# RWKV scan: both the growth matrix and its transpose come from TensorE, and VectorE masks the transpose in PSUM

## The chip, the cores and the metric

The kernel runs on one core of one Trainium2 chip. The time is that of one launch on the device, in microseconds. Three runs of the kernel before took 2248.98 to 2252.11 us, with a median of 2251.27 us.

## The reference

One trunk layer of a diffusion backbone: 256 latent tokens and 256 context tokens of width 2048 go through a shared input projection, two token mixers (RWKV-7 and gated linear attention), a gated merge and a SwiGLU feed-forward layer. The change lies in the RWKV-7 mixer. For each of 16 heads and two directions it runs this recurrence over a state of 64 x 64, first over the context and then, from the state reached, over the latent tokens:

```
def step(s, inp):
    w_t, k_t, v_t, kk_t, a_t = inp[:5]
    sa = jnp.einsum('bhvk,bhk->bhv', s, kk_t)
    s = (s * w_t[:, :, None, :] - sa[..., None] * (kk_t * a_t)[:, :, None, :]
         + v_t[..., None] * k_t[:, :, None, :])
    if not want_out:
        return s, None
    return s, jnp.einsum('bhvk,bhk->bhv', s, inp[5])
```

## The kernel before

The scan works in chunks of 64 tokens. The 512 tokens make eight chunks in each direction, so there are 16 half-chunks, forward (`f`) and backward (`b`) in turn; four chunks of each direction are context, four are latent. All 16 heads go together: a tile of 128 partitions x 512 columns holds 16 blocks of 64 x 64. A product over all heads is a set of 16 matmuls of 64 x 64 in float32, and the profile lists two matmul records for each, 32 for a set.

Within a chunk the recurrence becomes the inverse of a triangular 64 x 64 matrix, I minus the masked scores of decayed keys (`ldr`, `q12`). The inverse grows from the diagonal in five levels, each doubling the size of the blocks that are already inverted, and a last product joins the two halves. A level multiplies the matrix so far (`first`, then `grown`) with a masked `step`, which is taken from the transpose of that matrix. TensorE contracts over partitions, so one of the two factors must be held transposed.

Before the change the chain of a level is: TensorE makes the product (`grow`, line 1694) in one of the PSUM tiles `pa` and `pb`, in turn by level; VectorE transposes the 64 x 64 blocks out of PSUM into `turned` (line 1463) and multiplies them with the mask of the level into `step` (line 1465); ScalarE copies the product itself to `grown` (line 1577), after VectorE has read it; TensorE starts the next level. The first level takes `first`, which VectorE writes with a predicated copy out of the scores (line 1479), and transposes like the others. After the fifth level `close` transposes one quarter of the matrix into `cross` (line 1499), and `inverse` joins the halves.

The function `run` writes out the order of all engines. Round n of its loop holds three half-chunks at once: the scores and preparation of half-chunk n, the five levels of half-chunk n - 1, and the right-hand side, solution, output and state of half-chunk n - 2. Every engine walks the same list and executes what it has of it, in order; semaphores do the rest. SyncE loads the next chunk's inputs (`ldr`, `kkv`, `rc`) when their tiles come free. All of this is unrolled: the scan's TensorE code is one straight line.

Of the kernel before, what the change touches and what calls it, by code (L numbers as in the profile page):

```python
# [20 lines left out]
P = 128  # L21
# [5 lines left out]
C = 64  # L27
# [1200 lines left out]
def phase_rwkv_scan(nc, A, out, env, y_sum, yb, raw):  # L1228
# [13 lines left out]
    with ExitStack() as st:  # L1242
        masks = alloc(st, "masks", [P, 2, 3 + GROW, C])
# [16 lines left out]
        turned = pair_of("turned", [U8, C])  # L1260
        step = pair_of("step", [U8, C])
# [64 lines left out]
        def level(d, l):  # L1326
            return (pb if l % 2 else pa)[d]
# [16 lines left out]
        def run(step):  # L1344
# [5 lines left out]
            for n in range(len(HALVES) + 2):  # L1350
# [29 lines left out]
                go("open", now)  # L1380
# [7 lines left out]
        with nc.Block() as block:  # L1388
# [27 lines left out]
            def _(dve):  # L1416
# [5 lines left out]
                for h in range(2):  # L1422
                    own = eye[HEAD[h], HEAD[h]]
                    dve.tensor_scalar(half_eye[HEAD[h]], own.unsqueeze(1).broadcast_to([C, U8, C]), 0.5, None, ALU.mult).then_inc(sm("init", 0), 1)
                    for t in cross + first:
                        dve.tensor_copy(t[HEAD[h]], own.unsqueeze(1).broadcast_to([C, U8, C])).then_inc(sm("init", 0), 1)
# [3 lines left out]
                dve.wait_ge(sm("init", 0), 16)  # L1430
# [62 lines left out]
                def close(c, d):  # L1493
                    low, high = (32, 0) if d else (0, 32)
                    dve.wait_ge(sm("grown", d), c * GROW + GROW)
# [7 lines left out]
                def open_(c, d):  # L1503
                    dve.wait_ge(sm("first", d), c + 1)
                    if c:
                        dve.wait_ge(sm("step", d), c * GROW)
                    turn(c, d, 0, first[d][:])
# [17 lines left out]
                def output(c, d):  # L1525
                    if not adds(c):
# [6 lines left out]
                         close=close, open=open_, inverse=inverse, state=state, output=output))  # L1533

            @block.scalar
            def _(act):
                act.wait_ge(sm("init", 0), 16)
# [43 lines left out]
                def close(c, d):  # L1581
                    act.wait_ge(sm("level", d), c * GROW + GROW)
                    act.activation(quads(grown[d][:]), narrow(level(d, GROW - 1)), ACT.Copy).then_inc(sm("grown", d), 1)
# [22 lines left out]
            def _(pe):  # L1606
                gates.multiply(pe, 0, KT)
                pe.wait_ge(sm("init", 0), 16)
# [19 lines left out]
                def scores1(c, d):  # L1628
# [11 lines left out]
                    for j, h in UNITS:  # L1640
                        last = pe.matmul(by_token(pb[d], j, h), feat(q12[d][:, :, 0, :], j, h), feat(ldr[d][:, 1], j, h),
                                         start=True, stop=True)
                    last.then_inc(sm("n", d), 1)

                def scores2(c, d):
# [9 lines left out]
                    if latent(c):  # L1655
                        pe.wait_ge(sm("first", d), c + 1)
# [12 lines left out]
                def tokens(c, d):  # L1669
                    pe.wait_ge(sm("in_kkv", d), c * 16 + 16)  # L1670
                    pe.wait_ge(sm("first", d), c + 1)
# [1230 lines left out]
```

## Time and profile before

| what | value |
|---|---|
| median of three runs | 2251.27 us |
| profiled execution | 2254.09 us, span 2252.2 us |
| TensorE busy | 2045.4 us, 91% of the span |
| VectorE busy | 1363.5 us, 61% |
| ScalarE busy | 789.7 us, 35% |
| mean granted TensorE clock | 0.951 |
| scan, from 984.0 to 1286.7 us | 302.7 us: TensorE 213.27, VectorE 234.78, ScalarE 116.33 us busy |

The span runs from the first to the last instruction on the core. Shares of busy time are averages over stages with different limits. The scan is the one stage in which TensorE is far from filled, and in which VectorE is busier than TensorE.

### The profile page before, as it was taken

The page shows a single profiled execution, that of the slowest core. Times are in us where ns is not written, and L with a number is a line of the kernel's source. Part 1 is how long each engine was busy: PE and PEld are TensorE (multiplying, and loading weights), DVE is VectorE, ACT ScalarE, POOL GpSimd, SP SyncE. Part 2 cuts the span into 40 slices and gives each one's busy share as a digit, 9 for nine tenths or more (in the row PEclk, how much of TensorE's full clock was granted, in tenths as well). Part 3 has the DMA queues.
Part 4 walks back from the last instruction along what each step waited for, and adds up shares of the span by engine and source line. Part 5 has one row for each costly group of instructions (what it writes and reads, how often), then busy time and mean ns, then how long its engine had stood idle before and what let it go on. Part 6 is the DMA issues. An engine that isn't in the chain of part 4 may idle for free. (4 is left out here: it accounts for less than half of the span.)

```text
span 2252.2 us, 38698 instructions
## 1 busy us (share of the span) xinstructions
PE 2045.4 (91%) x16787; PEld 1684.7 (75%) x16787; DVE 1363.5 (61%) x1287; ACT 789.7 (35%) x858; POOL 275.8 (12%) x135
## 2 busy tenths in 40 slices
PE   7679999999899989966666799989999999999997
PEld 3268888888589867656666688778888888888886
DVE  3465666665438447768877778466565656554444
ACT  1231111113162225524433365344443434333333
POOL 0242213124105214401000020000000000000000
PEclk9589999999899999988999999999999999999998
DMA  9978888886353378986444187545555555555552
GB/s 334 348 272 327 314 308 305 311 310 181 106 155 103 85 210 260 302 189 171 85 85 87 46 192 260 210 132 179 194 187 194 187 187 186 186 199 193 188 200 97
DMA packets 406151, 454.17 MB, mean 202 GB/s; under 512 B 107550, under 2 KB 356750, under 8 KB 388734
## 3 DMA queue, kind: packets, MB, share of 16 engines
q1 hardware_dynamic: 398400, 441.04, 61.3%
q10 hardware_dynamic: 7614, 11.10, 1.3%
q8 instruction: 110, 1.80, 0.3%
q14 instruction: 27, 0.22, 0.0%
HBM read 413.89 MB, written 38.22 MB: 201 GB/s over the span
## 5 line engine op out<-in xcount | busy, mean ns | idle before, releaser
L215 DVE TENSOR_TENSOR f_w_lo<-t_w_raw,f_w_hi 128x2048 fp32r<-128x2048 f32 x132 | 302.5, 2291 | 307.7 <-ACT f_w_hi L209 307.7
L270 PE MATMUL pf<-h,f_w_hi 128*128 128x512 f32 x1320 | 463.9, 395 | 0.0
L209 ACT ACTIVATE f_w_hi<-t_w_raw 128x2048 fp32r<-128x2048 f32 x132 | 253.4, 1920 | 446.3 <-PE pf L270 283.5
L269 PE MATMUL pf<-h,f_w_lo 128*128 128x256 f32 x1320 | 367.4, 278 | 0.3 <-DVE h L2586 0.3
L270 PEld LDWEIGHTS pf<-h,f_w_hi 128*128 128x128 f32 x1320 | 247.6, 188 | 54.3
L269 PEld LDWEIGHTS pf<-h,f_w_lo 128*128 128x128 f32 x1320 | 248.3, 188 | 4.6 <-DVE h L2586 0.6
L209 ACT ACTIVATE p_w_hi<-h_w_raw 128x2048 fp32r<-128x2048 f32 (+1 forms) x52 | 96.4, 1903 | 340.6 <-DVE stage L726 252.1
L261 PE MATMUL p_in<-h,p_w_lo 128*128 128x512 f32 (+1 forms) x512 | 199.3, 389 | 0.0
L259 PE MATMUL p_in<-h,p_w_hi 128*128 128x512 f32 (+1 forms) x512 | 199.3, 389 | 0.0
L260 PE MATMUL p_in<-h,p_w_hi 128*128 128x512 f32 (+1 forms) x512 | 199.2, 389 | 0.0
L2782 PE MATMUL d_out<-f_w_hi,hid 128*128 128x512 f32 x704 | 178.8, 394 | 6.1 <-DVE f_w_lo L215 6.1
L858 DVE SCALAR_TENSOR_TENSOR late_acc<-h_of_x,siluc,late_acc 128x2048 f32<-128x2048 f32 x60 | 160.6, 2676 | 38.7 <-DMA h_of_x<-in_ada_w 37.1
L215 POOL TENSOR_TENSOR p_w_lo<-h_w_raw,p_w_hi 128x2048 fp32r<-128x2048 f32 (+1 forms) x26 | 123.5, 4752 | 314.3 <-ACT p_w_hi L209 314.3
L2782 PEld LDWEIGHTS d_out<-f_w_hi,hid 128*128 128x128 f32 x704 | 133.7, 190 | 34.9 <-DVE f_w_lo L215 6.9
L904 PE MATMUL po<-h_of_x,gate_w 128*128 128x256 f32 x576 | 132.5, 388 | 2.6 <-DMA gate_w<-in_w_in 1.0
L904 PEld LDWEIGHTS po<-h_of_x,gate_w 128*128 128x128 f32 x576 | 110.6, 195 | 19.7 <-issue 2.5
L261 PEld LDWEIGHTS p_in<-h,p_w_lo 128*128 128x128 f32 (+1 forms) x512 | 95.7, 187 | 20.5
L260 PEld LDWEIGHTS p_in<-h,p_w_hi 128*128 128x128 f32 (+1 forms) x512 | 95.7, 187 | 20.4
L259 PEld LDWEIGHTS p_in<-h,p_w_hi 128*128 128x128 f32 (+1 forms) x512 | 95.7, 187 | 20.4
L270 PE MATMUL p_in<-h,p_w_hi 128*128 128x512 f32 x300 | 108.7, 404 | 0.0
L215 DVE TENSOR_TENSOR m_w_lo<-t_w_raw,h 128x2048 fp32r<-128x2048 f32 x32 | 74.7, 2344 | 45.5 <-ACT h L209 45.4
L904 PE MATMUL r_pg<-h_of_x,gate_w 128*128 128x256 f32 x384 | 90.6, 394 | 11.1 <-PEq L101 6.9
(417 smaller groups left out, 3371.1 us busy)
## 6 DMA issues: line engine op xcount, KB each, us to landing
h_of_x<-in_ada_w SPq DMA_DIRECT2D x64, 1024.0 KB, 5.0
h_w_raw<-in_w_in SPq DMA_DIRECT2D x51, 1024.0 KB, 7.3
t_w_raw<-in_ffn_w_gate SPq DMA_DIRECT2D x44, 1024.0 KB, 5.1
t_w_raw<-in_ffn_w_up SPq DMA_DIRECT2D x44, 1024.0 KB, 5.1
t_w_raw<-in_ffn_w_down SPq DMA_DIRECT2D x44, 1024.0 KB, 4.9
h_w_raw<-in_ada_w SPq DMA_DIRECT2D x32, 1024.0 KB, 8.8
gate_w<-in_w_in SPq DMA_DIRECT2D x32, 1024.0 KB, 5.9
t_w_raw<-in_w_out SPq DMA_DIRECT2D x16, 1024.0 KB, 5.6
```

Of the source, the lines that this page charges most:

```text
L209: act.activation(self.hi[:, m % self.S, 0:w], self.raw[:, s, 0:w], ACT.Copy)\
L215: eng.tensor_tensor(self.lo[:, m % self.S, 0:w], self.raw[:, s, 0:w], b32(self.hi[:, m % self.S, 0:w]), ALU.subtract)\
L259: pe.matmul(o, wh, xh, start=first, stop=False)
L260: pe.matmul(o, wh, xl, start=False, stop=False)
L261: return pe.matmul(o, wl, xh, start=False, stop=last)
L269: pe.matmul(hi, wl, x[:, 0, k, :], start=False, stop=False)
L270: return pe.matmul(both, wh, x[:, :, k, :], start=False, stop=last)
L858: dve.scalar_tensor_tensor(out=acc, in0=self.raw[:, t % 2], scalar=scalar, in1=acc, op0=ALU.mult, op1=ALU.add).then_inc(self.used, 1)
L904: mm = pe.matmul(self.banks[t % nb][:, 0:SEQ], self.raw[:, t % 2, k * P:(k + 1) * P], self.hx[:, k, :], start=k == 0, stop=k == KT - 1)
L2782: return pe.matmul(pd[4 * b + c][:], hid[:, part, t, b * P:(b + 1) * P], v[:, t % 2, 512 * c:512 * c + 512], start=first, stop=stop)
```

## The change

Each level now makes two products with the same factors: the matrix in `pa` as before, and with the two factors exchanged its transpose in `pb`. VectorE masks the transpose straight out of `pb` into `step`, and ScalarE copies the matrix out of `pa` into `grown`. No level is transposed by VectorE. The scores are made twice as well, once with each order of the factors, and two predicated copies write `first` and `opening` (the first level's step). The fifth level's transpose is made only in the 32 columns of each block that `close` needs, and `close` masks them into `cross`. `step` has two tiles for each direction, used in turn. The mask table has one mask more.

```
...
-        turned = pair_of("turned", [U8, C])
-        step = pair_of("step", [U8, C])
+        opening = pair_of("opening", [U8, C])
+        steps = [pair_of(f"step{n}", [U8, C]) for n in range(2)]
...
-                go("open", now)
...
-                def turn(c, d, l, src):
-                    dve.transpose(turned[d][:], src).then_inc(sm("turned", d), 1)
-                    dve.wait_ge(sm("turned", d), c * GROW + (l + 1))
-                    dve.tensor_tensor(quads(step[d][:]), quads(turned[d][:]), mask(LEVEL + l, d), ALU.mult)\
+                def stage(c, d, l):
+                    dve.wait_ge(sm("back", d), c * GROW + l)
+                    dve.tensor_tensor(quads(step_of(d, l)[:]), narrow(pb[d]), mask(LEVEL + l, d), ALU.mult)\
                        .then_inc(sm("step", d), 1)
-                def stage(c, d, l):
-                    dve.wait_ge(sm("step", d), c * GROW + l)
-                    dve.wait_ge(sm("level", d), c * GROW + l)
-                    turn(c, d, l, narrow(level(d, l - 1)))
...
-                    dve.wait_ge(sm("n", d), c + 1)
-                    dve.copy_predicated(quads(first[d][:]), mask(LOWER, d).bitcast(mybir.dt.uint32), narrow(pb[d]))\
-                       .then_inc(sm("first", d), 1)
+                    dve.wait_ge(sm("nt", d), c + 1)
+                    dve.copy_predicated(quads(first[d][:]), mask(LOWER, d).bitcast(mybir.dt.uint32), narrow(pb[d]))
+                    dve.copy_predicated(quads(opening[d][:]), mask(LEVEL, d).bitcast(mybir.dt.uint32), narrow(pb[d], 1))\
+                       .then_inc(sm("step", d), 1)
...
-                    for h in range(2):
-                        dve.transpose(cross[d][64 * h + low:64 * h + low + 32, :, high:high + 32],
-                                      grown[d][64 * h + high:64 * h + high + 32, :, low:low + 32])\
-                           .then_inc(sm("cross", d), 1)
...
+                    dve.tensor_tensor(quads(cross[d][:])[:, :, :, at], narrow(pb[d])[:, :, :, at],
+                                      mask(LEVEL + GROW, d)[:, :, :, at], ALU.mult).then_inc(sm("cross", d), 1)
...
-                    act.wait_ge(sm("turned", d), c * GROW + (l + 1))
-                    act.activation(quads(grown[d][:]), narrow(level(d, l - 1)), ACT.Copy).then_inc(sm("grown", d), 1)
+                    act.wait_ge(sm("level", d), c * GROW + l)
+                    act.activation(quads(grown[d][:]), narrow(pa[d]), ACT.Copy).then_inc(sm("grown", d), 1)
...
+                    for j, h in UNITS:
+                        last = pe.matmul(by_token(pb[d], j, h, 1), feat(ldr[d][:, 1], j, h), feat(q12[d][:, :, 0, :], j, h),
                                          start=True, stop=True)
-                    last.then_inc(sm("n", d), 1)
+                    last.then_inc(sm("nt", d), 1)
...
                     src, of = (grown, held(l - 1)) if l else (first, tok)
+                    at = joined(d) if l == GROW - 1 else slice(0, C)
                     for j, h in UNITS:
-                        last = pe.matmul(placed(l)(level(d, l), j, h), of(step[d], j, h), of(src[d], j, h),
+                        last = pe.matmul(placed(l)(pb[d], j, h)[:, at], of(src[d], j, h), of(step_of(d, l), j, h)[:, at],
+                                         start=True, stop=True)
+                    last.then_inc(sm("back", d), 1)
+                    for j, h in UNITS:
+                        last = pe.matmul(placed(l)(pa[d], j, h), of(step_of(d, l), j, h), of(src[d], j, h),
                                          start=True, stop=True)
                     last.then_inc(sm("level", d), 1)
...
+                    pe.wait_ge(sm("cross", d), c + 1)
...
```

The waits move with this. The token transposes and the latent score set (`r1s`) now wait for the semaphore `step`, which the second predicated copy raises, where they waited for `first`. The first growth set waits for both flip copies, and the own part waits for `cross`, which reads the bank that the own part writes.

Three places show the new order. The first is TensorE's queue in a context round, from the first level of a half-chunk to the third; `S_f`, `rhs_f` and the like belong to the half-chunk before. Before the change:

```order
L1694 MATMUL pa<-first_b,step_b 64x64 x16
L1719 MATMUL pb<-S_f,q_f 64x64 x16
L1694 MATMUL pb<-grown_b,step_b 64x64 x16
L1726 MATMUL pa<-rhs_f,xt_f 64x64 x16
L1694 MATMUL pa<-grown_b,step_b 64x64 x16
```

TensorE in the same place of the changed kernel:

```order
L1686 MATMUL pb<-opening_b,first_b 64x64 x16
L1690 MATMUL pa<-first_b,opening_b 64x64 x16
L1716 MATMUL pb<-S_f,q_f 64x64 x16
L1686 MATMUL pb<-step_b,grown_b 64x64 x16
L1690 MATMUL pa<-grown_b,step_b 64x64 x16
L1723 MATMUL pa<-rhs_f,xt_f 64x64 x16
L1686 MATMUL pb<-step_b,grown_b 64x64 x16
L1690 MATMUL pa<-grown_b,step_b 64x64 x16
```

Each level has a set into `pb` ahead of its set into `pa`, so five sets of matmuls have become eight, and the order of the others is kept.

The second is TensorE's queue at the end of such a round, from the fourth level of one half-chunk to its join, with the scores of the next half-chunk and its three groups of transposes between. Before the change:

```order
L1694 MATMUL pb<-grown_b,step_b 64x64 x16
L1641 MATMUL pb<-ldr_f,q_f 64x64 x16
L1652 MATMUL pa<-q_f,ldr_f 64x64 x16
L1694 MATMUL pa<-grown_b,step_b 64x64 x16
L1666 MATMUL pb<-ident,kkv_f 128x128 x4
L1666 MATMUL pa<-ident,ldr_f 128x128 x4
L1666 MATMUL pb<-ident,ldr_f 128x128 x4
L1711 MATMUL pb<-vt_b,t2r_b 64x64 x16
L1703 MATMUL pa<-cross_b,grown_b 64x64 x16
```

TensorE there in the changed kernel, in the round whose growing half-chunk is forward:

```order
L1686 MATMUL pb<-step_f,grown_f 64x64 x16
L1690 MATMUL pa<-grown_f,step_f 64x64 x16
L1630 MATMUL pb<-ldr_b,q_b 64x64 x16
L1633 MATMUL pb<-q_b,ldr_b 64x64 x16
L1644 MATMUL pa<-q_b,ldr_b 64x64 x16
L1686 MATMUL pb<-step_f,grown_f 64x32 x16
L1690 MATMUL pa<-grown_f,step_f 64x64 x16
L1658 MATMUL pb<-ident,kkv_b 128x128 x4
L1658 MATMUL pa<-ident,ldr_b 128x128 x4
L1658 MATMUL pb<-ident,ldr_b 128x128 x4
L1708 MATMUL pb<-vt_f,t2r_f 64x64 x16
L1699 MATMUL pa<-cross_f,grown_f 64x64 x16
```

Three sets are added here: one for each of the two levels, and the transposed scores (line 1633).

The third is VectorE's queue over the end of a context round. Before the change, from the fourth level's transpose:

```order
L1463 STREAM_TRANSPOSE turned_b<-pb 128x512
L1465 TENSOR_TENSOR step_b<-turned_b,masks 128x512
L1479 COPY_PREDICATED first_f<-masks,pb 128x512
L1485 TENSOR_TENSOR t2r_f<-pa,masks 128x8x64
L1499 STREAM_TRANSPOSE cross_b<-grown_b 32x8x32 x2
L1463 STREAM_TRANSPOSE turned_f<-first_f 128x512
L1465 TENSOR_TENSOR step_f<-turned_f,masks 128x512
L1438 SCALAR_TENSOR_TENSOR b_b<-keep,ldr_b 128x512
L1511 SCALAR_TENSOR_TENSOR xt_b<-pa,half_eye 128x512
```

VectorE there in the changed kernel:

```order
L1466 TENSOR_TENSOR step_b<-pb,masks 128x512
L1475 COPY_PREDICATED first_f<-masks,pb 128x512
L1476 COPY_PREDICATED opening_f<-masks,pb 128x512
L1482 TENSOR_TENSOR t2r_f<-pa,masks 128x8x64
L1495 TENSOR_TENSOR cross_b<-pb,masks 128x8x32
L1440 SCALAR_TENSOR_TENSOR b_b<-keep,ldr_b 128x512
L1500 SCALAR_TENSOR_TENSOR xt_b<-pa,half_eye 128x512
```

All transposes are gone, a second predicated copy stands where the opening transpose and mask stood, and `cross` is one masked multiply.

## Rows read from the trace of the kernel before

**Rows 1.** The page: its head, and the third part's instruction queue.

```profile
span 2252.2 us, 38698 instructions
...
q8 instruction: 110, 1.80, 0.3%
```

**Rows 2.** Stages of the scan: us; PE, PEld, DVE, ACT, POOL busy; clock; DMA.

```profile
1074.50:1090.90 16.40, 11.29 (x419) 10.06 (x408) 13.64 (x21) 7.07 (x13) 0.00 (x0) 0.90 0.46 83
...
1165.00:1186.60 21.60, 14.53 (x576) 13.42 (x568) 15.74 (x23) 7.68 (x14) 0.00 (x0) 0.92 0.44 77
...
1249.60:1267.70 18.10, 13.02 (x568) 11.70 (x564) 15.10 (x23) 5.87 (x11) 0.00 (x0) 1.00 0.01 4
...
sum 302.70, PE 213.27 PEld 189.85 DVE 234.78 ACT 116.33 POOL 6.41; mean PE 15.23 PEld 13.56 DVE 16.77 ACT 8.31 POOL 0.46
```

**Rows 3.** TensorE's waits in the scan: total us, times, longest us.

```profile
PE pb L1694 <- DVE step_b L1465: 11.8, 10, 1.7
PE pb L1694 <- DVE step_f L1465: 10.4, 10, 1.7
PE pa L1694 <- issue: 8.2, 6, 2.8
PE pb L1694 <- issue: 7.8, 7, 2.0
PE pa L1694 <- DVE step_b L1465: 5.7, 7, 1.6
PE pa L1694 <- DVE step_f L1465: 5.0, 7, 1.6
```

**Rows 4.** Timeline of TensorE in a latent round: start, us, instructions, idle before.

```profile
1209.70 0.57 PE L1719 MATMUL pb<-S_b,q_b 64*64 64x64 f32 x21 [0.68 <-issue]
1210.51 0.69 PE L1694 MATMUL pb<-grown_f,step_f 64*64 64x64 f32 x32 [0.24 <-DVE step_f L1465]
1211.06 1.15 PE L1726 MATMUL pa<-rhs_b,xt_b 64*64 64x64 f32 x32
1212.02 1.13 PE L1734 MATMUL pb<-q_b,S_b 64*64 64x64 f32 x32
1213.00 0.44 PE L1694 MATMUL pa<-grown_f,step_f 64*64 64x64 f32 x10
1216.29 0.51 PE L1694 MATMUL pa<-grown_f,step_f 64*64 64x64 f32 x19 [2.85 <-issue]
...
1218.14 0.23 PE L1758 MATMUL pa<-vt_b,s2t_b 64*64 64x64 f32 x3
1219.69 0.28 PE L1760 MATMUL pa<-u_b,s1t_b 64*64 64x64 f32 x4 [1.32 <-issue]
```

**Rows 5.** DMA queues from 984 to 1286 us: packets, MB, share.

```profile
q8 instruction: 62, 1.02, 1.4%
```

**Rows 6.** DMA queues from 1253 to 1274 us, the only queue listed.

```profile
q8 instruction: 6, 0.10, 1.8%
```

**Rows 7.** DMA queues from 1208.5 to 1213.3 us, the only queue listed.

```profile
q1 hardware_dynamic: 4409, 1.12, 130.7%
```

**Rows 8.** DMA queues from 1213.3 to 1214.8 us, the instruction queue.

```profile
q8 instruction: 1, 0.02, 5.5%
```

**Rows 9.** Single lines of the scan: ns shortest/median/longest, first and last start.

```profile
L1463 DVE STREAM_TRANSPOSE turned_f<-pa x16: 704/717/718, 990.3 to 1255.0; 128x512 f32<-128x512 f32 x16
...
L1465 DVE TENSOR_TENSOR step_f<-turned_f,masks x40: 691/693/694, 987.0 to 1260.9; 128x512 f32<-128x512 f32 x40
...
L1479 DVE COPY_PREDICATED first_f<-masks,pb x8: 714/722/732, 985.0 to 1243.4; 128x512 f32<-128x512 uint32 x8
...
L1490 DVE TENSOR_TENSOR r_f<-pb,masks x4: 681/682/691, 1121.2 to 1245.1; 128x512 f32<-128x512 f32 x4
...
L1499 DVE STREAM_TRANSPOSE cross_f<-grown_f x16: 431/436/441, 1002.9 to 1264.9; 32x256 f32<-32x256 f32 x16
...
L1577 ACT ACTIVATE grown_f<-pa x16: 577/598/600, 991.1 to 1255.8; 128x512 f32<-128x512 f32 x16
```

More of the change, by code:

```diff
@@ L1324, in placed, with step_of, joined @@
             return by_token if l % 2 else by_feature
-        def level(d, l):
-            return (pb if l % 2 else pa)[d]
+        def step_of(d, l):
+            return steps[l % 2][d] if l else opening[d]
+        def joined(d):
+            return slice(0, C // 2) if d else slice(C // 2, C)
         LAST = NCH - 1
@@ L1424, in _ @@
                     dve.tensor_scalar(half_eye[HEAD[h]], own.unsqueeze(1).broadcast_to([C, U8, C]), 0.5, None, ALU.mult).then_inc(sm("init", 0), 1)
-                    for t in cross + first:
+                    for t in cross + first + opening:
                         dve.tensor_copy(t[HEAD[h]], own.unsqueeze(1).broadcast_to([C, U8, C])).then_inc(sm("init", 0), 1)
@@ L1493, in close @@
                 def close(c, d):
-                    low, high = (32, 0) if d else (0, 32)
-                    dve.wait_ge(sm("grown", d), c * GROW + GROW)
+                    at = joined(d)
+                    dve.wait_ge(sm("back", d), c * GROW + GROW)
                     if c:
                         dve.wait_ge(sm("k", d), c)
-                    for h in range(2):
-                        dve.transpose(cross[d][64 * h + low:64 * h + low + 32, :, high:high + 32],
-                                      grown[d][64 * h + high:64 * h + high + 32, :, low:low + 32])\
-                           .then_inc(sm("cross", d), 1)
[L1503 to L1507, printed above, removed]
+                    dve.tensor_tensor(quads(cross[d][:])[:, :, :, at], narrow(pb[d])[:, :, :, at],
+                                      mask(LEVEL + GROW, d)[:, :, :, at], ALU.mult).then_inc(sm("cross", d), 1)
                 def inverse(c, d):
@@ L1532, in _ @@
                 run(dict(prepare=prepare, prepare1=prepare1, prepare2=prepare2, prepare3=prepare3, stage=stage, scores1=scores1, scores2=scores2,
-                         close=close, open=open_, inverse=inverse, state=state, output=output))
+                         close=close, inverse=inverse, state=state, output=output))
             @block.scalar
             def _(act):
-                act.wait_ge(sm("init", 0), 16)
+                act.wait_ge(sm("init", 0), 20)
                 def prepare(c, d):
@@ L1582, in close @@
                     act.wait_ge(sm("level", d), c * GROW + GROW)
-                    act.activation(quads(grown[d][:]), narrow(level(d, GROW - 1)), ACT.Copy).then_inc(sm("grown", d), 1)
+                    act.activation(quads(grown[d][:]), narrow(pa[d]), ACT.Copy).then_inc(sm("grown", d), 1)
                 def rhs_copy(c, d):
@@ L1655, in scores2 @@
                     if latent(c):
-                        pe.wait_ge(sm("first", d), c + 1)
+                        pe.wait_ge(sm("step", d), c * GROW + 1)
                         for j, h in UNITS:
@@ L1670, in tokens @@
                     pe.wait_ge(sm("in_kkv", d), c * 16 + 16)
-                    pe.wait_ge(sm("first", d), c + 1)
+                    pe.wait_ge(sm("step", d), c * GROW + 1)
                     if latent(c):
@@ L1689, in grow @@
                         pe.wait_ge(sm("s1t", d), c + 1)
[L1690 removed]
                         pe.wait_ge(sm("s2t", d), c + 1)
                     src, of = (grown, held(l - 1)) if l else (first, tok)
+                    at = joined(d) if l == GROW - 1 else slice(0, C)
                     for j, h in UNITS:
[L1694 removed]
+                        last = pe.matmul(placed(l)(pb[d], j, h)[:, at], of(src[d], j, h), of(step_of(d, l), j, h)[:, at],
+                                         start=True, stop=True)
+                    last.then_inc(sm("back", d), 1)
+                    for j, h in UNITS:
+                        last = pe.matmul(placed(l)(pa[d], j, h), of(step_of(d, l), j, h), of(src[d], j, h),
                                          start=True, stop=True)
@@ L2849, in scan_masks @@
         m[:, d, 2] = i < t if d else i > t
-        for l in range(5):
-            m[:, d, 3 + l] = joins(i, t, l, d) | (i == t)
+        for l in range(6):
+            m[:, d, 3 + l] = joins(i, t, l, d) | (i == t) & (l > 0)
     return {"scan_masks": m}
```

13 lines of the change are left out of this document (6 added, 7 removed).

## The prediction

> **What bounds the kernel now.** I start from the page: a span of 2252.2 us and one queue that carries instructions [rows 1]. The change touches only the RWKV scan, so the next view is the table of stages. Its fourteen stretches cover the scan, 302.7 us. Three of them are single rounds of the loop: a context round (16.4 us), a latent round with its loads (21.6 us) and a latent round near the end, when nothing is left to load (18.1 us; the DMA share is 0.01 against 0.44) [rows 2]. No engine fills these rounds. VectorE is busy for 13.64 of 16.4 us, TensorE for 11.29. So a wait bounds the round, and the list of TensorE's waits must say which.
>
> It names two kinds [rows 3]. The growth products of line 1694 wait for VectorE's masked step, 11.8 + 10.4 + 5.7 + 5.0 = 32.9 us in all: that is the wait which the change attacks. Beside it stand waits put down to "issue", 8.2 and 7.8 us before line 1694 alone. "Issue" means that nothing in the program was waited for. What is it? The timeline of TensorE in a latent round answers [rows 4]. TensorE goes on at 1209.70 after such a gap, executes 21 + 3 x 32 + 10 = 127 matmul records, stops in the middle of a set of independent matmuls at 1213.44, and goes on 2.85 us later. The next page of records runs from 1216.29 to 1218.37, and then there is a gap again, until 1219.69. The gaps sit at a fixed number of records, whatever the code is: TensorE has run out of instructions.
>
> The DMA view, cut to small windows, agrees. In the whole scan the instruction queue moved 62 packets, 1.02 MB, or 16 KB each [rows 5]. By the counts in [rows 2] (419 matmul records in a context round, some 570 in a latent one) the sixteen half-chunks hold about 8 x 419 + 8 x 570 = 7,900 records, so a packet brings some 127 of them, which is the 127 of the timeline. From 1208.5 to 1213.3 the queues were busy with data and no instruction packet came [rows 7]; one came between 1213.3 and 1214.8 [rows 8], and TensorE went on at 1216.29. So TensorE has one further page at most at hand, asks late, and the packet stands behind the scan's data in the queues. In the quiet stretch from 1253 to 1274 six packets came in 21 us, 3.5 us each [rows 6]. A page whose code takes only 2.1 us (1216.29 to 1218.37) [rows 4] still costs about 3.5 us, and more while data is loading. I read the scan as paced by instruction pages wherever VectorE does not hold TensorE longer.
>
> **A rule weighed against this.** The rows show a stop of 2.85 us at a page's end [rows 4]. The Trainium skill, "Runtime: NRT & Kernel Launch", section "Instruction fetch mechanics", says that an engine's instructions come in blocks of 16 KiB, that the next block is fetched while the present one executes, and that the cost of crossing a block is mostly hidden. The block size agrees with the 62 packets of 1.02 MB; the hiding does not. By the rule the added matmuls would cost their execution alone; by the rows, a page's price for each 127 records.
>
> **The change, part by part.** *VectorE* loses per half-chunk five transposes of 0.71 us, one of five masked multiplies of 0.69 us and two narrow transposes of 0.44 us (lines 1463, 1465, 1499) [rows 9]. It gains one predicated copy of 0.72 us (as line 1479) and one masked multiply over half the columns. The four masked multiplies that stay now read PSUM; line 1490 is such a multiply and takes 0.68 us [rows 9], so they cost the same. For the half-width one the trace has no row: at least half of 0.68, at most all of it; I take 0.4. Sum: 5 x 0.71 + 0.69 + 2 x 0.44 - 0.72 - 0.4 = 4.0 us per half-chunk, 64 us over 16. VectorE's share of a context round falls from 13.6 to 9.6 us, and it stops being close to a bound.
>
> *TensorE* gets six more sets of 16 matmuls per half-chunk: the transposed scores and the transposed product of each of five levels (the fifth over 32 columns, with as many instructions). A set is 32 records in the timeline, for example 0.55 us from 1210.51 to 1211.06 and, at the lower granted clock, 0.96 us from 1211.06 [rows 4]. Execution alone is thus 6 x 0.55 = 3.3 to 6 x 0.96 = 5.8 us per half-chunk. In pages it is 6 x 32 = 192 records, 1.5 pages per half-chunk, 24 pages over the scan: 62 become 86.
>
> *ScalarE* does as many copies as before, but waits for the product instead of VectorE's transpose.
>
> *Waits that are added.* The token transposes and the latent score set now wait for the second predicated copy, 0.72 us later; the flips and everything to the inverse stand behind them in TensorE's queue. The first growth set waits for the second flip copy too, and the own part for the masked close. Each is between nothing (a paced page has 3.5 - 2.1 = 1.4 us of slack) and 0.72 us x 16 = 12 us. I take them as hidden by the pages.
>
> *Start-up.* Four more small copies, and a mask table one eighth larger, lie beside the gate products that TensorE runs first. Bare they would cost under 4 x 0.72 = 3 us; I take nothing.
>
> **The sum.** First a check on the scan as it is: 62 pages x 3.5 us = 217 us. Loads cost 21.6 - 18.1 = 3.5 us per latent round [rows 2]; for the 14 rounds or so with loads that is 49 us. Together 266 us, so 37 us of the 302.7 are waits that the pages don't cover, close to the 32.9 us that TensorE waits for the step [rows 3]. After the change: 86 x 3.5 = 301 us, plus the loads' 49 us, is 350 us. Of the 37 us of other waits most should vanish, since the step follows the product directly and TensorE is now behind on pages anyway; I keep 8. That is 358 us, 55 us more than now. The ends: no other wait kept and half of the loads' delay absorbed gives 326 us (+23); all the 37 us kept gives 387 us (+84). The profiled execution took 2254.1 us, 2.8 over the median of the three runs, so the forecast against the runs is 2251.3 + 55 = **2306 us**, own range 2274 to 2336.
>
> **The rivals.** *The fetch is hidden and the chain of levels shortens (faster).* Speaking for it: many page ends show no gap, and the step's 32.9 us are real. A level now takes 2.49 us from set to set (1210.51 to 1213.00), of which 0.71 + 0.69 us are VectorE. Afterwards it would be two sets and ScalarE's copy of 0.60 us [rows 9]: 0.55 + 0.69 + 0.60 and about 0.1 of handing over, 1.94 us. Four such hops save 2.2 us, the opening 0.7 us, and the transposed scores give 0.55 back: 2.3 us per half-chunk, 37 us, **2214 us**. It decides if a page is asked for more than one page ahead; the bare 2.85 us speaks against it. This is the time that the skill's rule would give.
>
> *No change.* TensorE's six sets replace VectorE's transposes in the same waiting time: pages are asked for so steadily that 86 x 3.5 = 301 us is all, and the loads' delay falls into it. 2251 us. Against it: a packet behind data is late whatever TensorE does [rows 7, 8].
>
> *The added pages come at the present mean price.* 302.7 / 62 = 4.9 us for each of 24 pages, with every old wait kept: +117 us, **2368 us**. For it: at the lower clock the code of a page alone takes about 3.8 us, and no slack is left for waits. Against it: the waits for the step lose their transpose.
>
> **How the numbers follow.** Forecast 0.76, fetch hidden 0.12, no change 0.05, mean price 0.07. The range takes in the no-change case and the forecast with some way towards the mean price: 2250 to 2345 us; it leaves out 0.19. Faster by over 0.2% (about what a measurement of this kernel can tell from no change) is the first rival, 0.12; within it 0.05; slower 0.83.
>
> **What would show it.** In the new profile: about 24 more packets in the instruction queue (110 now on the page); TensorE's "issue" waits inside the scan up by several times; the waits for the step much smaller; VectorE's busy time down by some 64 us; no more than 1 or 2 us of change outside the scan. If the scan is shorter than 300 us, the pages were not what paced it, and the reading of the gaps is wrong. If "issue" stays as it is and TensorE waits for ScalarE's copies instead, the time may be right but the step is wrong.

## The result and the profile after

The changed kernel takes 2323.86 us (median of four runs, 2321.55 to 2326.03), the kernel before 2250.12 us beside it. The ratio is 1.0307, 95% interval 1.0282 to 1.0333: 73.7 us slower, 17.9 us above the forecast of 2306 us and inside its own range. The profiled execution took 2321.55 us.

The page of the changed kernel, its head, its busy times and the instruction queue (packets, MB, share), answers to [rows 1]:

```profile
span 2319.7 us, 44672 instructions
...
PE 2096.9 (90%) x19859; PEld 1734.7 (75%) x19859; DVE 1300.5 (56%) x1195; ACT 787.9 (34%) x858; POOL 275.9 (12%) x135
...
q8 instruction: 134, 2.20, 0.4%
```

The instruction queue moved 24 packets more than before, 134 against 110. TensorE executed 3,072 more matmul records, which is 6 sets x 32 x 16 half-chunks. VectorE is busy for 63.0 us less (1363.5 us on the page of before). The span grew by 67.5 us.

The same stages as in [rows 2], in the changed kernel: a context round, a latent round with loads, a quiet latent round, and the whole scan up to the first product behind it (us; PE, PEld, DVE, ACT, POOL busy; clock; DMA share; GB/s):

```profile
1095.60:1115.90 20.30, 14.38 (x632) 13.35 (x628) 9.83 (x14) 7.04 (x14) 0.00 (x0) 0.92 0.33 69
...
1256.80:1282.20 25.40, 19.50 (x764) 18.17 (x757) 11.67 (x17) 7.63 (x14) 0.00 (x0) 0.80 0.35 67
...
1307.10:1330.50 23.40, 16.09 (x764) 14.64 (x758) 11.15 (x16) 5.96 (x11) 0.00 (x0) 1.00 0.02 5
984.00:1353.28 369.28, 262.78 (x10840) 240.44 (x10829) 169.31 (x238) 115.60 (x211) 6.75 (x2) 0.91 0.36 76
```

The scan went from 302.7 us [rows 2] to 369.3, +66.6; what follows it took 965.5 us before and 966.4 after. Rounds of each kind grew by 3.8 to 5.3 us, the quiet one too, although no data moves there and TensorE's granted clock is 1.00. Over the whole scan the granted clock is 0.91 in both kernels, so the clock is not what the change costs. VectorE, which filled 13.64 us of a context round, fills 9.83 of 20.30. It cannot be what is last there.

TensorE's waits in the scan (total us, times, longest), which answer to [rows 3]:

```profile
PE pb L1686 <- issue: 35.2, 23, 3.6
PE pa L1690 <- issue: 20.6, 13, 3.8
...
PE pb L1686 <- ACT grown_b L1566: 3.2, 8, 0.8
PE pb L1650 <- DVE opening_f L1476: 2.5, 4, 0.7
```

The waits for the step, 32.9 us in [rows 3], are gone: no row of this list has TensorE's matmuls wait for the masked step. What the list gained is "issue". Its 13 such rows sum to 89.1 us, against 35.6 us in 11 rows of the same list of before. TensorE is idle in the scan for 302.7 - 213.3 = 89.4 us before and for 369.3 - 262.8 = 106.5 us after, so its waits other than "issue" fell from 53.8 to 17.4 us. The scan's +66.6 us are 49.5 us more of busy time, 53.5 more of "issue" and 36.4 less of other waits.

The timeline of TensorE in the context round (start, us, instructions, idle before), as [rows 4] showed a latent round:

```profile
1099.37 0.50 PE L1686 MATMUL pb<-step_b,grown_b 64*64 64x64 f32 x18 [1.62 <-issue]
1099.66 0.68 PE L1690 MATMUL pa<-grown_b,step_b 64*64 64x64 f32 x32
1100.13 1.10 PE L1723 MATMUL pa<-rhs_f,xt_f 64*64 64x64 f32 x32
1101.12 0.69 PE L1686 MATMUL pb<-step_b,grown_b 64*64 64x64 f32 x32
1101.61 0.43 PE L1690 MATMUL pa<-grown_b,step_b 64*64 64x64 f32 x13
1104.06 0.80 PE L1690 MATMUL pa<-grown_b,step_b 64*64 64x64 f32 x18 [2.02 <-issue]
...
1109.39 0.28 PE L1686 MATMUL pb<-step_b,grown_b 64*64 64x32 f32 x6
1111.35 0.48 PE L1686 MATMUL pb<-step_b,grown_b 64*64 64x32 f32 x19 [1.67 <-issue]
```

Count from gap to gap: 18 + 32 + 32 + 32 + 13 = 127 records, then a stop in the middle of a set whose operands are all there, as before the change. From 1104.06 to the next stop stand 254, two pages, of which the first ended without a gap. From one start after a gap to the next is 4.7 us for the single page and 7.3 us for the two.

In the quiet round every page ends in a gap. Its starts after a gap, one after the other:

```profile
1312.59 1.03 PE L1723 MATMUL pa<-rhs_b,xt_b 64*64 64x64 f32 x29 [1.10 <-issue]
...
1315.96 0.63 PE L1741 MATMUL pb<-t2r_b,vt_b 64*64 64x64 f32 x28 [0.36 <-issue]
...
1319.45 0.63 PE L1686 MATMUL pb<-step_f,grown_f 64*64 64x64 f32 x28 [1.41 <-issue]
...
1323.07 1.10 PE L1644 MATMUL pa<-q_b,ldr_b 64*64 64x128 f32 x32 [1.51 <-issue]
...
1326.78 0.21 PE L1690 MATMUL pa<-grown_f,step_f 64*64 64x64 f32 x1 [1.21 <-issue]
```

From start to start are 3.4, 3.5, 3.6 and 3.7 us, 3.55 in the mean, at a granted clock of 1.00 and with nothing to load. This is the price of a page, read in the changed kernel itself.

Of VectorE's lines, the one that the prediction had no row for is the half-width close (ns shortest, median, longest):

```profile
L1495 DVE TENSOR_TENSOR cross_f<-pb,masks x8: 411/420/425, 1004.7 to 1326.0; 128x256 f32<-128x256 f32 x8
```

It takes 0.42 us, where 0.4 was taken; the full masked multiply of line 1466 takes 0.691 us as before.

### The profile page after: what moved, and what is told of

It reads as the page before. It is cut to its first block and busy times, and to the rows that moved or that the text cites. A ratio compares the mean times of both kernels' runs of the same rounds, so it can differ in the third digit from the quotient of the medians.

```text
span 2319.7 us, 44672 instructions
## 1 busy us (share of the span) xinstructions
PE 2096.9 (90%) x19859; PEld 1734.7 (75%) x19859; DVE 1300.5 (56%) x1195; ACT 787.9 (34%) x858; POOL 275.9 (12%) x135
## 5 line engine op out<-in xcount | busy, mean ns | idle before, releaser
L270 PE MATMUL pf<-h,f_w_hi 128*128 128x512 f32 x1320 | 468.7, 397 | 0.0
L260 PEld LDWEIGHTS p_in<-h,p_w_hi 128*128 128x128 f32 (+1 forms) x512 | 95.7, 187 | 20.6
```

Source lines behind the costliest of these rows:

```text
L260: pe.matmul(o, wh, xl, start=False, stop=False)
L270: return pe.matmul(both, wh, x[:, :, k, :], start=False, stop=last)
```

## The experiments

The theory: the added instructions cost their pages, whatever they do. The rivals: the added matmuls cost their execution, or the new chain of waits costs its hand-overs. A third question is where the 63 us that VectorE was relieved of went.

**Empty instructions in the kernel before.** 64 in each place where the change adds a set.

```
+ def pad():
+     for _ in range(64):
+         pe.nop(hint="pad", nofuse=True)
  def scores1(c, d):
+     pad()
...
  def grow(c, d, l):
+     pad()
```

> The kernel before, with 64 empty instructions in TensorE's queue ahead of the scores and ahead of each of the five growth sets: 384 for each half-chunk, as many as the six added matmul sets of the changed kernel hold, but with nothing to execute in the array, no PSUM write and VectorE's transposes kept. Theory (instruction pages): 24 more packets of 16 KB in the scan, 'issue' waits of TensorE up by several times, and the time up by 50 to 100 us, as much as the change or more. Rival (the added sets cost their execution on the array): the array does nothing more, so at most 20 us more. Rival (the chain of levels is longer by ScalarE's copy): the chain is that of before, no change.

Ratio 1.1718 (1.1691 to 1.1744), 2640.28 us. The packets are 134 as intended, but the timeline of TensorE in this kernel shows another price:

```profile
1307.04 1.13 PE L1700 MATMUL pa<-grown_b,step_b 64*64 64x64 f32 x32 [4.21 <-issue]
```

TensorE stands 4.21 us ahead of this set for 64 empty instructions, 66 ns each; 6,144 of them would make 404 us, and the run is 387 us slower. They priced themselves and not the pages: nothing follows for the theory.

**Weight loads in the same places.** Instead of empty instructions, 64 small weight loads that no matmul uses: the change's instruction count, without its matmuls, its chain or its writes.

```
+ def pad():
+     for n in range(64):
+         own = eye[HEAD[n % 2], 0:C // 2].bitcast(mybir.dt.bfloat16)
+         pe.ldweights(own, tile_position=(C * (n % 2), C * (n // 2 % 2)))
```

> The kernel before, with 64 bare weight loads of a constant 64x64 tile (bf16 view, one instruction each) in TensorE's queue ahead of the scores and of each of the five growth sets: 384 instructions more for each half-chunk, as in the changed kernel, without a matmul, a PSUM write or a change of the chain; VectorE's transposes stay, and the loads stand ahead of the waits. The empty instructions of the run before took 66 ns each and told nothing of pages; weight loads stand in the trace of the kernel before at some 14 ns apart. Theory (instruction pages): 134 packets, and 50 to 90 us more than the kernel before, as in the changed kernel. Rival (execution of the added sets, or the chain through ScalarE's copy): the loads fit into the waits for VectorE's step, at most 20 us more.

Ratio 1.0371 (1.0345 to 1.0397), 85.1 us slower than the kernel before. Its page, its waits, the timeline of its weight loads and its scan, in this order:

```profile
PE 2093.6 (90%) x16787; PEld 1770.2 (76%) x22931; DVE 1367.5 (58%) x1287; ACT 790.6 (34%) x858; POOL 275.0 (12%) x135
...
q8 instruction: 134, 2.20, 0.4%
```

```profile
PE pb L1701 <- issue: 44.9, 23, 5.2
PE pa L1701 <- issue: 26.8, 47, 2.3
```

```profile
1205.22 0.47 PEld L1631 LDWEIGHTS <-ident 64*64 64x64 bf16 x54 [0.77 <-issue]
```

```profile
984.00:1374.89 390.89, 262.38 (x7778) 276.60 (x13921) 239.81 (x335) 120.07 (x216) 6.41 (x2) 0.79 0.35 74
```

The matmuls are those of the kernel before, 16,787; the loads are 6,144 more, and 6,144 / 24 packets = 256 instructions a page. A load takes 0.47 / 54 = 8.7 ns, so all of them execute in 53 us. Instructions that compute nothing cost as much as the change does. Their execution alone, if none of it were hidden, would be 53 of the 85.1 us. The matmuls of the scan, as many as before, are also busy for 262.4 us where they were for 213.3, at a granted clock of 0.79 against 0.91. So this run doesn't yet part pages from execution and clock; the next but one does better.

**Twice as many weight loads.** `range(64)` becomes `range(128)`.

> The same with 128 weight loads in each place, 48 pages more than the kernel before. Theory: now every wait of the scan lies under the pages, so the second 24 pages cost their full price of 3.6 to 4.1 us each, 86 to 98 us over the run with 64. Rival (what counts is the execution of the loads): the second half costs what the array needs for it, 256 loads a page at 7 ns, 1.8 us for each of 24 pages, 43 us.

Ratio 1.0749 (1.0721 to 1.0777), 2417.22 us. The second 24 pages cost 81.0 us, 3.4 us each: somewhat less than the 86 to 98 us of the theory and nearly twice the 43 of the rival. The scan of this kernel, its columns as in the stages above, and its instruction queue in 40 us of it:

```profile
984.00:1449.56 465.56, 276.17 (x7707) 350.31 (x19865) 237.75 (x332) 118.28 (x211) 6.73 (x2) 0.73 0.29 60
```

```profile
q8 instruction: 11, 0.18, 2.1%
```

Eleven packets in 40 us are one every 3.6 us. But the granted clock is 0.73 in this scan (0.91 before), and TensorE's weight loads of all kinds are busy for 350 of its 466 us, so execution fills much of a page's time here. The price of 3.4 us is measured; how it splits is not.

**The change's execution without its instructions.** The kernel before with one long matmul in each place where the change adds a set of 16 small products; the set behind it overwrites the result.

```
+ def long(p):
+     pe.matmul(p[:, 0:BANK // 2], eye[:], masks[:, 0, 0:4, :].rearrange("p n c -> p (n c)"),
+               start=True, stop=True)
  def scores1(c, d):
...
+     long(pb[d])
...
  def grow(c, d, l):
...
+     long(level(d, l))
```

> The kernel before with one fp32 matmul of 128x256 ahead of the set, behind its waits, in each of the six places of a half-chunk where the change adds a set of 16 small products; the set then overwrites what it wrote, so the output is the same. By the gate products of line 904 (576 records of this shape busy for 131.6 us, two records a matmul) such a matmul executes in some 0.46 us, about as long as a set of the change (0.47 to 0.55 us), but it is 4 instructions instead of 64: execution without the instructions, 96 x 0.46 = 44 us in the scan and 1 to 2 more instruction pages instead of 24. If pages are what the change costs, most of it goes into the pages' slack: 0 to 20 us, ratio 1.000 to 1.009, 'issue' of TensorE below that of the kernel before. If the execution of the added sets is what the change costs, 44 to 74 us, ratio 1.020 to 1.033. In between both have a share. The two runs with weight loads don't settle this, since their loads also execute (8.7 ns each, 53 us for 6,144) and TensorE's granted clock was lower in them.

Ratio 1.006 (1.0037 to 1.0083): 13.2 us slower, inside what the pages gave and far below what execution gave. The page, the timeline of TensorE, its first waits in the scan and the scan of this kernel:

```profile
PE 2086.9 (92%) x16979; PEld 1695.5 (75%) x16979; DVE 1366.4 (60%) x1287; ACT 788.4 (35%) x858; POOL 277.6 (12%) x135
...
q8 instruction: 111, 1.82, 0.4%
```

```profile
1219.39 0.70 PE L1629 MATMUL pb<-masks,ident 128*128 128x256 f32 x2 [1.17 <-DVE step_f L1465]
1220.02 0.69 PE L1702 MATMUL pb<-grown_f,step_f 64*64 64x64 f32 x32
```

```profile
PE pb L1629 <- DVE step_b L1465: 12.8, 13, 1.2
...
PE pa L1766 <- issue: 3.0, 4, 0.9
PE pa L1659 <- issue: 3.0, 2, 2.9
```

```profile
984.00:1298.62 314.62, 258.62 (x7968) 203.45 (x7969) 237.09 (x335) 116.86 (x215) 6.73 (x2) 0.98 0.44 90
```

From the long matmul's start to the set's are 0.63 us, more than a set of the change takes. 96 of them execute for some 60 us, and 13.2 us of it show. More than half of the rest went into TensorE's stops: "issue" fell from 35.6 us in the list of before to 12.7 us in eight rows, the other waits from 53.8 to 43.3 us. What remains goes with the clock: without the 60 us TensorE is busy for 199 us in this scan, for 213 before, at a granted clock of 0.98 against 0.91. Had the clock stayed, the run might have shown 13 + 15 = 28 us (an estimate). One page was added, not 24. TensorE's busy time grows by 45.3 us in this scan and by 49.5 in that of the change, and the change costs 73.7 us. So the rival of execution falls: TensorE had room for most of the change's arithmetic, and had none for its instructions. The long matmul stands behind the wait for the step and ahead of the set, so it also lengthens each level by 0.63 us, and even that was mostly hidden.

**The change with the transposed products cut to 8 columns.** All its instructions stand, each moves an eighth of the data.

```
- at = joined(d) if l == GROW - 1 else slice(0, C)
+ at = slice(joined(d).start, joined(d).start + 8) if l == GROW - 1 else slice(0, 8)
```

> The changed kernel, with the transposed products of the five levels cut from 64 (the fifth 32) moving columns to 8; the number of instructions stays. The growth steps are then masked from stale columns, so the inverse is not computed. Theory (instruction pages): the page count stays 134 and the time stays within 6 us of the changed kernel. Rival (execution): a set of 32 records goes from 0.5 us towards a fraction of it, five sets in 16 half-chunks, so 20 to 35 us less than the changed kernel.

Ratio 1.0295 (1.0272 to 1.0318), 2320.04 us, 3.8 us less than the change, with intervals that overlap. The single-line view of this kernel:

```profile
L1686 PE MATMUL pb<-step_f,grown_f x1024: 166/199/272, 997.0 to 1332.9; 64*64 64x8 f32 x171
```

The record itself shortens only from 219 to 199 ns (medians), so the edit took away little execution, and the granted clock in its scan was 0.86 (0.91 in the change's). This run says less than the one with long matmuls: it gives no sign that the moved columns are what the 73.7 us are.

**The change with VectorE's transposes put back, unused.** One behind each step and behind the opening.

```
+ dve.wait_ge(sm("step", d), c * GROW + l + 1)
+ dve.transpose(dead[d][:], step_of(d, l)[:])
```

> The changed kernel, with VectorE's five transposes for each half-chunk put back as work that nobody reads (a copy of the step, and of the opening, transposed into a spare tile right after it is written). Theory (instruction pages): VectorE's relief bought nothing that the scan could use, so 80 transposes of 0.7 us, 57 us of VectorE, come back and the time rises by 0 to 12 us over the changed kernel. Rival (the relief was worth its time and the added matmuls cost twice what the difference shows): 30 to 57 us more.

Ratio 1.0323 (1.0298 to 1.0347), 3.4 us above the change. The scan in this kernel:

```profile
984.00:1360.95 376.95, 265.41 (x10837) 243.18 (x10828) 223.40 (x317) 116.46 (x211) 6.44 (x2) 0.90 0.36 74
```

VectorE is busy there for 223.40 instead of 169.31 us, and the kernel hardly notices. In the changed kernel VectorE's time is worth 3.4 / 54.1 = 6% of itself, and the intervals of the two ratios overlap, so it can't be told from nothing.

**The kernel before without the five transposes.** The step is masked from the product as it stands, so it is not the transposed matrix and the output is another.

```
- dve.transpose(turned[d][:], src).then_inc(sm("turned", d), 1)
- dve.wait_ge(sm("turned", d), c * GROW + (l + 1))
- dve.tensor_tensor(quads(step[d][:]), quads(turned[d][:]), mask(LEVEL + l, d), ALU.mult)\
+ dve.tensor_tensor(quads(step[d][:]), src if l else quads(src), mask(LEVEL + l, d), ALU.mult)\
```

> The kernel before without VectorE's five transposes for each half-chunk: the step is masked from the matrix itself, so it is nothing but the diagonal and the inverse is not computed. TensorE's instructions stay as they are, ScalarE copies after the mask. VectorE loses 80 transposes of 0.71 us, 57 us, with no matmul added: what the change would have gained if its added sets cost nothing. Theory (the scan is paced by pages wherever VectorE does not hold it longer): at most the 37 us of waits that the pages do not cover, so 10 to 37 us less than the kernel before. Rival (VectorE bounds the scan): about 57 us less. Rival (pages bound it everywhere): within 5 us.

Ratio 0.9966 (0.995 to 0.9982), 7.9 us faster: between the 10 to 37 us of the theory and the 5 us of pages everywhere, and far from the 57 us of VectorE as the bound. The scan in this kernel:

```profile
984.00:1280.00 296.00, 205.61 (x7723) 183.76 (x7712) 182.05 (x253) 116.74 (x210) 6.91 (x2) 0.94 0.45 93
```

VectorE's busy time falls from 234.78 [rows 2] to 182.05 us, and 7.9 of these 52.7 us come back. TensorE's waits other than "issue" fall from 53.8 to 38.3 us, and "issue" rises from 35.6 to 52.1: what VectorE no longer holds, the pages hold. ScalarE's copy waits for the mask here, so a level's way from set to set is hardly shorter: the run prices VectorE's relief, not the shorter hop.

**One set alone: the transposed scores.** The kernel before with the transposed scores and the second predicated copy; the levels are transposed by VectorE as before.

```
+ for j, h in UNITS:
+     last = pe.matmul(by_token(pb[d], j, h, 1), feat(ldr[d][:, 1], j, h), feat(q12[d][:, :, 0, :], j, h),
...
+ dve.copy_predicated(quads(opening[d][:]), mask(LEVEL, d).bitcast(mybir.dt.uint32), narrow(pb[d], 1))\
```

> One part of the change alone on the kernel before: the scores are made twice and the opening step is copied out of PSUM; the five levels are transposed by VectorE as before. One added set, 4 pages, and 0.7 us less of VectorE, in each of 16 half-chunks. Theory: four pages at the change's mean marginal price of 3 us are 12 us, less what VectorE's relief gives where the scan waits for it: between 8 us less and 12 us more than the kernel before. Rival (VectorE's relief is worth its time wherever it falls): 11 us less.

Ratio 1.0054 (1.0033 to 1.0075), 12.2 us slower, just past the edge of what the theory gave, for 4 pages (the queue moved 114 packets).

**One set alone: the first level's transposed product.**

```
+ if l == 0:
+     for j, h in UNITS:
+         last = pe.matmul(placed(l)(pb[d], j, h), of(src[d], j, h), of(step[d], j, h),
...
+ if l == 1:
+     dve.tensor_tensor(quads(second[d][:]), narrow(pb[d]), mask(LEVEL + 1, d), ALU.mult)\
```

> Another part alone: only the first level makes its transpose on TensorE, so only the second level's step is masked straight out of PSUM (into a tile of its own); all other steps as before. It is the hop before which TensorE waited longest for the step. One added set, 4 pages. Theory: as in the run with the scores alone, 8 us less to 12 us more than the kernel before, the better the more of VectorE's wait it takes. Rival (the relief is worth its time): 11 us less.

Ratio 1.0071 (1.0048 to 1.0094), 17.0 us slower, more than expected. TensorE's waits in the scan of this kernel:

```profile
PE pa L1713 <- issue: 12.1, 11, 3.1
PE pb L1738 <- issue: 9.9, 5, 5.2
PE pa L1713 <- DVE step_b L1472: 4.4, 4, 1.6
```

This is again 4 pages, here 4.2 us each. The waits for the step did fall, from 32.9 us [rows 3] to 7.7 us in three rows, though VectorE still transposes at the other levels. But "issue" rose from 35.6 to 59.3 us, and waits for ScalarE's copy of 4.1 + 2.6 us came in: the pages took more than the hop gave. Six such sets, at 12.2 to 17.0 us, would be 73 to 102 us; the change is at the lower end.

**Fewer instructions: two score sets in one.** The kernel before with the transposed scores and the latent output scores as one product of 128 columns, turned back by the transpose that VectorE makes anyway. The transpose turns blocks of 32 x 32, so the quarter off the diagonal is left out of `first`.

```
- last = pe.matmul(by_token(pb[d], j, h), feat(q12[d][:, :, 0, :], j, h), feat(ldr[d][:, 1], j, h),
-                  start=True, stop=True)
+ last = pe.matmul(by_token_pair(pb[d], j, h, n), feat(ldr[d][:, 1], j, h),
+                  q12[d][HEAD[h], j, 0:n, :].rearrange("p q c -> p (q c)"), start=True, stop=True)
```

> The kernel before, with the two score sets that share the stationary factor merged in the latent chunks: the scores are made transposed, beside the output scores, in one set of 64x128 products, and VectorE's opening transpose turns them back. TensorE has 16 matmuls fewer in each of eight half-chunks, 256 records or 2 pages. Theory (instruction pages): 108 packets in place of 110, and 6 to 14 us less than the kernel before, the larger part if the wait for the predicated copy that stood ahead of the removed set goes too. Rival (execution): the columns moved are as many, so within 2 us.

Ratio 1.0002 (0.9989 to 1.0015): two pages fewer (108 packets), and nothing gained; the expectation fell. The waits of TensorE in this kernel's scan hint at a reason:

```profile
PE pb L1667 <- DVE r_b L1492: 6.6, 4, 1.7
PE pb L1667 <- DVE r_f L1492: 6.3, 4, 1.7
```

The token transposes wait 12.9 us for VectorE's output scores, 4.1 us in the kernel before. The removed set stood beside work of VectorE that is last there, and a page would have its price only where TensorE is not held longer by something else. But "issue" did not fall either: it is 43.6 us here, 35.6 in the kernel before. So why two pages fewer gave nothing is argued, not shown.

**Light loads, in the changed kernel and in the one before.** Later chunks load one plane of each tile, with the decay's scale at zero, so that the numbers stay bounded; the output is another.

```
+ nl, nk = (3 * U8, 2 * U8) if c == 0 else (1, 1)
- sp.dma_start(ldr[d][:].rearrange("p a u t -> p (a u) t"), dir_d[d, :, :, at:at + C])\
+ sp.dma_start(ldr[d][:].rearrange("p a u t -> p (a u) t")[:, 0:nl], dir_d[d, :, 0:nl, at:at + C])\
```

> The changed kernel, with the loads of all chunks but the first cut to one of their 24, 16 or 8 planes (the later chunks then compute with old data, and the decay factor is held constant so that nothing overflows). Semaphores and order stay. Theory (instruction pages, with a packet standing behind data in the queues): the scan loses the 3 us or so that each loaded round costs, 30 to 50 us less than the changed kernel. Rival (the packets' lateness has nothing to do with the data): within 5 us.

> The kernel before with the same cut of its loads. Theory: the delay by data is the same number per round, but part of it lies under waits for VectorE, so 20 to 49 us less than the kernel before. Rival: within 5 us.

In the changed kernel the ratio falls from 1.0307 to 1.0193 (1.0173 to 1.0213), by some 26 us. In the kernel before it is 0.9916 (0.9893 to 0.9939), 17 to 19 us. Both are less than expected. Two latent rounds and the scan of the changed kernel with light loads, then the same of the kernel before with light loads; the second round of each is in the place of the quiet round:

```profile
1235.50:1258.30 22.80, 16.03 (x761) 14.52 (x752) 11.55 (x16) 7.55 (x14) 0.00 (x0) 1.00 0.03 8
...
1282.30:1306.20 23.90, 16.04 (x760) 14.59 (x752) 11.13 (x16) 5.96 (x11) 0.00 (x0) 1.00 0.02 4
...
984.00:1329.51 345.51, 246.15 (x10816) 222.85 (x10808) 170.12 (x237) 115.92 (x211) 6.41 (x2) 0.97 0.10 26
```

```profile
1174.90:1193.20 18.30, 13.18 (x572) 11.89 (x568) 15.50 (x23) 7.68 (x14) 0.00 (x0) 1.00 0.04 8
...
1229.40:1247.90 18.50, 13.03 (x572) 11.70 (x568) 15.11 (x23) 5.87 (x11) 0.00 (x0) 1.00 0.02 4
...
984.00:1270.14 286.14, 206.20 (x7708) 182.87 (x7707) 233.76 (x331) 115.63 (x211) 7.07 (x2) 0.92 0.10 29
```

With next to nothing to load these latent rounds take what the quiet one takes, some 3 us less than a loaded one, so the loads do cost time. It is not 3 us in every round, or 14 of them would give more than 17 to 26 us. And late packets are only a part of it. In the kernel before "issue" falls from 35.6 to 23.6 us and TensorE's busy time by 7.1 us. In the changed kernel "issue" falls only from 89.1 to 81.7 us, while TensorE is busy for 16.6 us less, at a granted clock of 0.97 against 0.91: most of the gain there came with the clock. Why the clock was lower with the loads is not known. Without data the changed kernel's rounds are still 4.5 to 5.4 us longer than those of the kernel before, so the change's price is not the data's doing.

## Why the prediction was right, and where its sum was off

**The mechanism held.** The gaps after 127 records are instruction pages: 256 instructions each by the count of loads and packets, 24 pages more as forecast, and one every 3.4 to 3.7 us in the changed kernel's quiet round (forecast 3.5). The long matmuls give the change's execution without its instructions for 13.2 us, at a higher granted clock; the weight loads reproduce its price without its matmuls (85.1 against 73.7 us), with execution of their own and a lower clock in it. A set alone, with the scan's granted clock at 0.92, costs 12.2 and 17.0 us.

**Two readings that were not right.** That the price of 3.5 us held is in part luck. The six packets in 21 us of [rows 6] are the rate at which that stretch used up pages: TensorE is busy there for 15.65 us and stands in "issue" for 2.3 only. And the set that takes 0.96 us from 1211.06 does not run "at the lower granted clock": the granted clock is 1.00 from 1211.06 to 1212.02, and line 1726 takes that long at full clock. A growth set of that kernel at a granted clock of 0.50 takes 0.90 us (from 1276.81 to 1277.71), so the upper bound for the execution was about right all the same.

**The rule that was weighed.** The fetch that the rival wanted hidden shows: in the changed kernel's quiet round TensorE stands for 0.4 to 1.5 us at the end of every page. The Trainium skill, "Runtime: NRT & Kernel Launch", section "Instruction fetch mechanics", calls the cost of crossing a block mostly hidden; for small matmuls the runs here disagree, and the measurement decides. With that the rival of 2214 us falls.

**The other rivals.** No change is refuted by the ratio. The present mean price, 4.9 us a page, was too high: 73.7 / 24 = 3.1 us a page, VectorE's relief included.

**The term that was mis-sized: "Loads cost 21.6 - 18.1 = 3.5 us per latent round [rows 2]; for the 14 rounds or so with loads that is 49 us."** The sum had these 49 us on both sides. The light loads put them at 17 to 19 us before and some 26 us after, so the change added some 8 us there (two differences of a few us each, so a rough figure). The two rounds also ran at granted clocks of 0.92 and 1.00, and 14.53 - 13.02 = 1.5 of the 3.5 us are TensorE's busy time.

The 37 us of other waits were what pages and loads leave over, so they were wrong with the loads, and so were the 8 us kept of them. At 3.55 us a page the scan before leaves 302.7 - 62 x 3.55 - 18 = 65 us, not 37, and the scan after 369.3 - 86 x 3.55 - 26 = 38 us, not 8. So the scan's +66.6 us come apart as +85 for pages, +8 for the loads and -27 for other waits, where the forecast had +84, nothing and -29, 55 us in all. The leftovers come by subtraction, and that their difference was forecast well from two wrong levels is luck; by TensorE's own list its waits other than "issue" fell by 36 us. Of the 73.7 - 55 = 18.7 us that the forecast of the difference missed, 11.6 lie in the scan and 0.9 behind it; the last 6.2 are that the medians are 73.7 us apart and the two profiled executions 67.5.

**Where the expected gain went.** VectorE's 63 us (forecast 64) were mostly never last. Put back unused they cost 3.4 us; taken from the kernel before, the transposes alone give 7.9 us. The 32.9 us of waits for the step did vanish from the list; at the growth products "issue" now stands in their place, 35.2 + 20.6 = 55.8 us against 8.2 + 7.8 before [rows 3].

**Added waits taken as hidden.** Nearly: the waits for the opening copy are four rows of 2.5, 1.2, 1.3 and 0.2 us, 5.2 us in all; the waits for ScalarE's copy at line 1686 are 3.2 + 1.7 = 4.9 us. The half-width close was priced well, and the start-up too: the scan's first product starts at 983.61 us, where it started at 984.18. What follows the scan moved by +0.9 us, where 1 to 2 were allowed.

**What stays open.** Of the 38 us left over, the waits of TensorE that the list names other than "issue" explain some 17 us. That waits within a page delay the asking for the next, so that they add to the pages' price, would explain the rest; it is argued, not shown. Why the granted clock of the scan differs between these runs (0.73 to 0.98) was not tested. How much the shorter hop of a level is worth by itself was not measured: the run that came nearest kept the hop's length.

No kernel of these runs that computes the reference beat the kernel before.

## What to carry to other kernels

Where TensorE's "issue" gaps come after a fixed number of records, instructions are what is last: an edit that gives TensorE 256 more costs about a page (here 3.0 to 4.2 us), and one that gives it fewer, longer instructions of the same execution may cost little. Relief for the engine that looks busiest is worth only what TensorE's waits for it are worth once the pages are paid. The reverse was not found: two pages fewer gave nothing here.

## What the runs showed of the hardware that was not expected

Sixty microseconds of added matmul execution cost 13.2 us, while 6,144 weight loads of 53 us cost 85.1 us. The granted clock of the scan went up to 0.98 in the first of these runs and down to 0.79 in the second (0.73 with twice the loads), from 0.91 in both kernels; with light loads it was 0.97 in the changed kernel. An empty instruction in TensorE's queue takes 66 ns, while a 64x64 bf16 weight load without a matmul takes 8.7 ns: empty instructions are no neutral padding. A 64x64 fp32 matmul record of 219 ns shrinks only to 199 ns when it moves 8 columns. And in the changed kernel's quiet round a page comes every 3.4 to 3.7 us though TensorE is busy for 16.1 of its 23.4 us only, with the instruction packets taking some 2% of the queues' time in such a stretch [rows 6].
